# The four pairs of x are loaded through ScalarE's DMA queue instead of SyncE's

**Trace summary.** One profiled execution on the slowest core, in us unless ns is written; L12 is line 12 of the kernel. 1 busy time (PEld: TensorE's weight loads), 2 busy tenths in 40 slices (PEclk: granted clock), 3 DMA queues, 4 the chain that ended last, 5 costly groups with the idle time before them and its releaser, 6 DMA issues.

```text
span 305.7 us, 5986 instructions; the slowest of 8 cores (304.0 to 305.7 us)
## 1 busy us (share of the span) xinstructions
PE 297.9 (97%) x2387; PEld 288.2 (94%) x2387; DVE 239.1 (78%) x439; ACT 179.4 (59%) x318; POOL 67.2 (22%) x48
## 2 busy tenths in 40 slices
PE   8989899999999999999999999999999999999996
PEld 7869798989999999999999999999999999999996
DVE  3797787888978885999999999999999964555510
ACT  4776887565757666766656656657667453333310
POOL 1000000000000001666466466466452000000000
PEclk9999999999999999999999999999999999999999
DMA  7998844114633753556545545645555568676300
GB/s 158 275 319 215 235 150 139 69 71 155 207 127 126 222 198 99 187 199 204 189 160 199 178 176 184 188 182 177 185 182 158 169 204 264 202 203 195 98 19 17
DMA packets 17271, 52.61 MB, mean 172 GB/s; under 512 B 1843, under 2 KB 4188, under 8 KB 17244
## 3 DMA queue, kind: packets, MB, share of 16 engines
q1 hardware_dynamic: 17200, 52.18, 54.3%
q10 hardware_dynamic: 44, 0.05, 0.2%
HBM read 51.16 MB, written 1.06 MB: 171 GB/s over the span
## 4 chain that ended last, share of the span: by engine, by line
PE 87%; DMA 5%; DVE 4%; SPq 1%; ACT 1%; issue 0%
PE psum L528 28%; PE psum L530 27%; PE psum L529 27%; DMA x_gains<-x 3%; DMA w_raw<-w_main 2%; PE psum L667 1%; PE psum L623 1%; PE psum L644 1%; PE psum L547 1%; DVE w_lo L426 1%; SPq L478 1%; SPq L482 1%; DVE u_lo L1019 0%; DVE w_lo L975 0%; DVE scratch L1025 0%
## 5 line engine op out<-in xcount | busy, mean ns | idle before, releaser
L528 PE MATMUL psum<-u_hi,w_hi 128*128 128x258 f32 (+2 forms) x496 | 144.3, 291 | 2.0 <-DVE w_lo L975 1.7
L529 PE MATMUL psum<-u_lo,w_hi 128*128 128x258 f32 (+2 forms) x496 | 141.1, 285 | 0.0
L530 PE MATMUL psum<-u_hi,w_lo 128*128 128x258 f32 (+2 forms) x496 | 141.0, 284 | 0.0
L763 ACT ACTIVATE w_hi<-w_raw 128x1024 fp32r<-128x1024 f32 (+1 forms) x91 | 93.9, 1035 | 36.7 <-PE psum L530 30.6
L426 POOL TENSOR_TENSOR w_lo<-w_raw,w_hi 128x512 fp32r<-128x512 f32 x40 | 66.1, 1672 | 163.7 <-ACT w_hi L763 163.7
L426 DVE TENSOR_TENSOR w_lo<-w_raw,w_hi 128x1024 fp32r<-128x1024 f32 (+1 forms) x71 | 84.2, 1190 | 21.4 <-ACT w_hi L763 21.4
L528 PEld LDWEIGHTS psum<-u_hi,w_hi 128*128 128x128 f32 x496 | 93.5, 189 | 4.9 <-DVE w_lo L975 2.2
L529 PEld LDWEIGHTS psum<-u_lo,w_hi 128*128 128x128 f32 x496 | 93.7, 189 | 0.3
L530 PEld LDWEIGHTS psum<-u_hi,w_lo 128*128 128x128 f32 x496 | 93.8, 189 | 0.0
L528 PE MATMUL psum<-g_hi,w_hi 128*128 128x256 f32 (+1 forms) x240 | 67.8, 283 | 0.0
L530 PE MATMUL psum<-g_hi,w_lo 128*128 128x256 f32 (+1 forms) x240 | 67.6, 281 | 0.0
(11 more groups left out here) (124 smaller groups left out, 201.2 us busy)
## 6 DMA issues: line engine op xcount, KB each, us to landing
w_raw<-w_main SPq DMA_DIRECT2D x67, 512.0 KB, 4.0
w_raw<-w_down SPq DMA_DIRECT2D x16, 448.0 KB, 4.2
w_raw<-w_down SPq DMA_DIRECT2D x8, 512.0 KB, 4.2
w_raw<-w_main SPq DMA_DIRECT2D x6, 256.0 KB, 6.8
bias<-bias_rows SPq DMA_DIRECT2D x2, 512.0 KB, 9.4
out<-h SPq DMA_DIRECT2D x8, 128.0 KB, 4.0
x_gains<-x SPq DMA_DIRECT2D x3, 260.0 KB, 6.7
x_gains<-x SPq DMA_DIRECT2D x1, 504.0 KB, 9.8
```

What stands on the lines that cost most here:

```text
L528: pe.matmul(o, hi, a_hi, start=first, stop=False)
L529: pe.matmul(o, hi, a_lo, start=False, stop=False)
L530: return pe.matmul(o, lo, a_hi, start=False, stop=last)
L763: act.activation(w_hi[:, u % SLOTS, 0:n], w_raw[:, u % RAW_SLOTS, 0:n], ACT.Copy).then_inc(w_hi_done, 1)
```

**Timings so far.**

| | before |
|---|---|
| median of 3 runs | 308.53 us (307.87 to 324.53) |
| profiled execution, its time | 307.8 us |
| its span, slowest of 8 cores | 305.7 us |
| TensorE matmul busy | 297.9 us (97%) |
| VectorE busy | 239.1 us (78%) |
| ScalarE busy | 179.4 us (59%) |
| mean DMA rate over the span | 172 GB/s |

**Computes.**

```python
u = rms_norm(h, norm_mix_g[l])
proj = jnp.einsum('bsd,de->bse', u, w_in[l])     # 1024 -> 2304
...                                              # gated short conv; sliding-window attention, window 128
y = jnp.concatenate([rms_norm(y_conv, ...), rms_norm(y_attn, ...)], axis=-1)
h = h + jnp.einsum('bse,ed->bsd', y, w_out[l])
u = rms_norm(h, norm_ffn_g[l])
up = causal_dwconv(jnp.einsum('bsd,df->bsf', u, w_up[l]), ffn_conv_w[l]) + ffn_conv_b[l]
g, val = up[..., :D_FF], up[..., D_FF:]
h = h + jnp.einsum('bsf,fd->bsd', jax.nn.silu(g) * val, w_down[l])
```

**Modification.** The four loads of the pairs of x leave SyncE's list of first loads and are issued by ScalarE at its start; the small table is issued after the first of them. The halves, the halo and all later loads stay in SyncE's queue, in the same order among themselves.

```diff
-START_LOADS = (("half", 0), ("x", 0), ("half", 1), ("x", 1), ("half", 2), ("x", 2), ("half", 3), ("x", 3),
-               ("halo", 0), ("half", 4), ("half", 5))
+START_LOADS = (("half", 0), ("half", 1), ("half", 2), ("half", 3), ("halo", 0), ("half", 4), ("half", 5))
...
-                elif kind == "x":
-                    part = slice(KD + n * X_STEP * TC if n else 0, KD + (n + 1) * X_STEP * TC)
-                    sp.dma_start(x_gains[:, part], x[:, part]).then_inc(x_loaded[n], 16)
...
-            act.dma_start(table_buckets, bias_consts).then_inc(table_loaded, 16)
+            for n in range(KD // X_STEP):
+                part = slice(KD + n * X_STEP * TC if n else 0, KD + (n + 1) * X_STEP * TC)
+                act.dma_start(x_gains[:, part], x[:, part]).then_inc(x_loaded[n], 16)
+                if n == 0:
+                    act.dma_start(table_buckets, bias_consts).then_inc(table_loaded, 16)
             act.preload_act_table_set(LN_EXP_SET)
```

**Effect.** The edit cost 0.6% of the run time.

| | before | after |
|---|---|---|
| median of the runs | 309.66 us (20 runs, 307.58 to 329.43) | 310.64 us (20 runs, 309.59 to 341.99) |
| ratio | | 1.006, 95% interval 1.0037 to 1.0084 |
| profiled execution, its time | 307.8 us | 309.92 us |
| its span, slowest core | 305.7 us | 307.9 us |
| spans of all 8 cores | 304.0 to 305.7 us | 307.1 to 307.9 us |

The kernel became slower by 0.6%, about 1.8 us, beyond its interval and against the forecast. The ratios leave out the executions in which a die ran at a lower granted clock (6 of 20 before and 2 of 20 after, up to 342 us), and without them the medians are 308.7 and 310.5 us.

The account below looks back on a forecast made before the run. The prediction took waits for input loads in the first twenty microseconds as the bound, with DMA engines full from 8.4 us; 0.6 us gained less 0.2 us charged gives 0.4 us off 308.2, so 307.8 us, range 306.5 to 309.2 us.

Parts of the forecast that it names:

- 0.8 us of slack takes most of its delay; I charge 0.2 us: Start, bias matmuls: the small table, second behind 264 KB of x, landed at 3.96 us before, matmuls began at 5.13; cost 0.2 us.
- The same bytes should end at about the same time less what is won in front.: Loads behind 8.4 us: DMA engines already full, no bytes removed, so only time won earlier should bring the end forward.
- A second queue may fill half of the holes in the DMA's start, a gain of about 0.6 us.: Early DMA slices, fourth to sixth and tenth: 1.2 us stand empty; filling half brings forward waits for x, second half, halo.
- ScalarE's table load: ScalarE's start: its x issues push this load back about 1.7 us, to 4.4 us, when its first half is due anyway.
- The strongest way to the other side: Start: queues share engines evenly, first half and table land a microsecond late, bias matmuls and later TensorE work slip; end 309.3 us.

**Why the prediction was wrong.**

It forecast 307.8 us, 0.4 us less than before; the kernel became 0.6% slower, some 1.8 us, with a profiled span of 307.9 us against 305.7 us. The main cause is that the change gave up the order of arrival in one queue, and two loads on which TensorE's early work hangs came some 3 us late: the bias table, put behind the first pair of x, and the fourth pair of x, which now shares the DMA engines with the halo. With the table put first again the kernel still took 1.0044 of the time before (1.0014 to 1.0075); with the halo and all loads behind it issued only after the second pair had landed, but the table second, also 1.0044 (1.0011 to 1.0076); with both it took 1.0006 (0.999 to 1.0021), which leaves little for a third cause.

- **"0.8 us of slack takes most of its delay; I charge 0.2 us"**, said of the bias table behind the first pair of x. This is the first of two steps that failed. The table landed at 5.0 to 8.2 us over the cores, where it was 3.0 to 4.1 us before, and on seven of eight cores TensorE idled 2.3 to 3.4 us in front of the bias matmuls. The prediction had also taken that wait as its only price. Two things came with it. TensorE came out of the pause at half rate: in the records of core 2, the granted clock was 0.50 from 8 to 14 us, that is 1.2 instead of 2.4 GHz, after 2.91 us of idling, and 0.91 from 14 to 17 us. And ScalarE's copy of the bias rows stands in program order before the second pair of x, so that pair was rounded at 11.93 instead of 8.72 us. By the section "What's actually happening" of the Trainium skill's page "TensorE: Matmul & The Clock Gate", an idle array falls to 1.2 GHz and activity releases it; the trace agrees: the seven cores that idled 2.3 to 3.4 us ran the small bias matmuls in 2.10 us, and core 0, which idled 0.22 us, in 1.16 us. A pause is not needed for the half rate, though, and the half rate alone is not the loss: on core 5 of the kernel before, TensorE had not reached the full rate by then, its small bias matmuls took 2.10 us without a pause in front, and the span was 304.7 us, among the shorter ones:

```profile
6.51 2.10 PE L583 MATMUL psum<-early 33*128 33x130 f32 x8
```

- **"The same bytes should end at about the same time less what is won in front."** The second step that failed. It is nearly true of the sum of the bytes (the rate from 8.4 to 17.2 us is 296 against 307 GB/s over all cores), and false of the ones that matter. From 9 to 11 us SyncE's and ScalarE's queues moved 107 and 106 packets, but 0.30 and 0.20 MB, since SyncE's were partly the halo's rows of 4 KB. Where ScalarE still waited for the fourth pair, it landed at 15.2 to 15.8 us; before, that pair was rounded from 12.2 to 12.6 us on every core. The halo, which nobody needs before the third unit, was issued earlier and took its share at the price of x, which the first unit needs. The Trainium skill's page "DMA: Bandwidth & Descriptors", section "Queues, rings and completion order", says that each DMA engine takes turns between its queues packet by packet; the trace agrees, with its 107 and 106 packets. Issuing the halo, and all that follows it, only after the second pair had landed, with the table first, gave ScalarE's queue 0.43 of 0.52 MB in that stretch, and the fourth pair was rounded at 11.6 to 13.7 us.

- **A second queue may fill half of the holes in the DMA's start, a gain of about 0.6 us.** No run shows such a gain in time. With both losses undone, all four pairs still on the second queue, the ratio was 1.0006: at most 0.1% faster by its interval. The holes are still there: in the kernel after, one slice of 0.55 us near 5 us moves 32 GB/s, where 7 GB/s were moved before. The Trainium skill's page "DMA: Bandwidth & Descriptors", section "Issuing engines are not separate DMA queues", says that issuing from two engines only saves issue time; the trace agrees: the halo was issued at 2.57 instead of 4.64 us and landed 11.7 instead of 9.8 us later, at 14.3 instead of 14.4 us.

- **ScalarE's table load.** It was said to end when the first half is due anyway. It is the load of the tables of ScalarE's functions, not of the bias table. It was pushed back by 2.5 us instead of 1.7, from 1.36 to 3.85 us, and ended at 5.13 us; the first half was rounded at 5.14 us instead of 4.43 us. The 0.7 us are small beside the rest and off the chain.

- **The strongest way to the other side**, the first half and the table a microsecond late and the end at 309.3 us, named half of the mechanism, the late table in front of the bias matmuls. It was too small by some three microseconds at the table and lacked the fourth pair.

The busy time misleads here. TensorE's busy time rose by 2.6 us (297.9 to 300.5), more than the span did, and its idle time did not rise, as though the slow clock were all of it. With eleven more fillers in front the clock was 1.00 throughout and the bias matmuls took 2.0 us again, yet the kernel took 1.0026 (0.9995 to 1.0057) of the time before: TensorE then waited 1.39 us, on the slowest core, for the fourth pair that came at 16.38 us. So filling the pause swaps half rate for waiting. How much of the 1.8 us is each one's share is not resolved, as the intervals of the ratios overlap: by the means of the core spans the kernel after was 1.6 us longer than before, and with more fillers 1.0 us longer.

**What to carry to other kernels.**

One queue is also an order: before loads are moved to a second one, list which consumer needs which load first, and look for what is behind them in the first queue, since it will move forward at their cost. A small load that opens a program-order chain (here 50 KB, ahead of the bias matmuls, VectorE's first split and ScalarE's second pair) should stay first in its queue; its price is not its own wait but all that stands behind it in the programs of three engines. When undoing one suspect returns little, undo it together with the second one before either is dismissed: here either cure alone left the ratio at 1.0044, and both together brought it to 1.0006. And when the intervals of the slowest core's times overlap, compare the means over all cores as well; they told +1.6, +1.0 and +0.2 us apart.

**What was not expected of the hardware.**

- A small load comes late out of proportion. On core 5 of the kernel after, ScalarE's queue had moved 0.38 MB by 7.0 us, more than the 264 KB of the first pair and the 50.5 KB of the table that were issued first, and the table was there only at 7.6 us. So the queue had gone on to later loads while a part of the table was still missing; why that part lags was not tried.
- The landing of early loads falls into two groups. The table behind the first pair arrived by 5.0 us on five cores and between 6.6 and 8.2 us on nineteen, in the kernel after, in the kernel with only the first pair on the second queue, and in the kernel that only holds the halo back. The hole in the DMA rate near 5 us lies between the two groups; that it makes them was not shown. With more fillers one core had it at 5.6 us, and with the table first and the halo held back one core had it at 6.0 us.
- The granted clock in the records is not always what the matmuls show. Cores 1 to 3 record 0.50 to 0.59 from 8 to 12 us; core 5 records 1.00 for the same stretch, while its matmuls of 258 columns start 0.21 us apart, and 0.12 us apart later: half the rate. The spacing of the matmuls, not the recorded clock, shows it there.
